# Low-part product of the attention scores over 128 rows instead of 64

**Trace summary.** One profiled execution on the slowest core, in us unless ns is written; L12 is line 12 of the kernel. 1 busy time (PEld: TensorE's weight loads), 2 busy tenths in 40 slices (PEclk: granted clock), 3 DMA queues, 4 the chain that ended last, 5 costly groups with the idle time before them and its releaser, 6 DMA issues.

```text
span 1317.4 us, 16274 instructions
## 1 busy us (share of the span) xinstructions
PE 1282.8 (97%) x6057; PEld 1050.7 (80%) x6065; DVE 715.6 (54%) x994; ACT 448.8 (34%) x699; POOL 90.6 (7%) x124
## 2 busy tenths in 40 slices
PE   7999999999999999999999999999999999999995
PEld 6888888888888777776768887888888888888884
DVE  5544444444485754565544557654764444444446
ACT  4222222222245643354443315442332222222221
POOL 2000000000051100000010021001300000000004
PEclk9999999999999999999999999999999999999998
DMA  7433333333327322112144214313343333333311
GB/s 233 135 96 96 96 96 96 96 96 96 96 84 205 86 62 78 48 49 63 50 138 134 96 48 150 116 55 96 97 128 96 96 96 96 96 96 96 96 48 64
DMA packets 163130, 128.03 MB, mean 97 GB/s; under 512 B 5121, under 2 KB 150545, under 8 KB 163089
## 3 DMA queue, kind: packets, MB, share of 16 engines
q1 hardware_dynamic: 159872, 116.44, 29.7%
q0 software_dynamic: 3008, 11.01, 2.5%
q10 hardware_dynamic: 208, 0.01, 0.0%
HBM read 123.25 MB, written 4.19 MB: 97 GB/s over the span
## 4 chain that ended last, share of the span: by engine, by line
PE 92%; DVE 3%; POOL 2%; DMA 1%; ACT 1%; issue 1%; SPq 0%; DVEq 0%; POOLq 0%; ACTq 0%
PE bank L598 19%; PE bank L600 19%; PE bank L599 19%; PE banks_scores L598 9%; PE banks_scores L600 9%; PE banks_scores L599 9%; PE bank L878 2%; PE banks_scores L830 2%; PE bank L860 1%; PE banks_scores L829 1%; DVE ring_lo L1404 1%; PE bank L616 1%; DVE stats L1436 1%; DMA raw<-in_ffn_w_gate 1%; DVE xT_lo L1404 1%
## 5 line engine op out<-in xcount | busy, mean ns | idle before, releaser
L1404 DVE TENSOR_TENSOR ring_lo<-raw,ring_hi 128x1024 fp32r<-128x1024 f32 x215 | 261.1, 1235 | 126.0 <-ACT ring_hi L1088 125.7
L598 PE MATMUL bank<-xT_hi,ring_hi 128*128 128x512 f32 (+1 forms) x728 | 280.2, 385 | 4.3 <-DVE ring_lo L1404 2.1
L1088 ACT ACTIVATE ring_hi<-raw 128x1024 fp32r<-128x1024 f32 x215 | 221.5, 1056 | 179.8 <-DMA raw<-in_ffn_w_up 90.2
L599 PE MATMUL bank<-xT_lo,ring_hi 128*128 128x512 f32 (+1 forms) x728 | 277.4, 381 | 0.0
L600 PE MATMUL bank<-xT_hi,ring_lo 128*128 128x512 f32 (+1 forms) x728 | 277.4, 381 | 0.0
L598 PEld LDWEIGHTS bank<-xT_hi,ring_hi 128*128 128x128 f32 x728 | 137.8, 189 | 31.4 <-issue 3.3
L600 PEld LDWEIGHTS bank<-xT_hi,ring_lo 128*128 128x128 f32 x728 | 137.8, 189 | 26.3
L599 PEld LDWEIGHTS bank<-xT_lo,ring_hi 128*128 128x128 f32 x728 | 138.0, 190 | 25.0
L598 PE MATMUL banks_scores<-xT_hi,ring_hi 128*128 128x512 f32 (+1 forms) x368 | 140.0, 380 | 0.0
L600 PE MATMUL banks_scores<-xT_hi,ring_lo 128*128 128x512 f32 (+1 forms) x368 | 139.8, 380 | 0.0
L599 PE MATMUL banks_scores<-xT_lo,ring_hi 128*128 128x512 f32 (+1 forms) x368 | 139.7, 380 | 0.0
(11 more groups left out here) (273 smaller groups left out, 1785.2 us busy)
## 6 DMA issues: line engine op xcount, KB each, us to landing
raw<-in_ffn_w_gate SPq DMA_DIRECT2D x44, 512.0 KB, 4.7
raw<-in_ffn_w_up SPq DMA_DIRECT2D x44, 512.0 KB, 4.2
raw<-in_ffn_w_down SPq DMA_DIRECT2D x44, 512.0 KB, 3.3
raw<-in_mix_w_in SPq DMA_DIRECT2D x34, 512.0 KB, 3.9
raw<-in_mem_w_k SPq DMA_DIRECT2D x8, 512.0 KB, 4.0
raw<-in_mix_w_out SPq DMA_DIRECT2D x8, 512.0 KB, 3.2
raw<-in_mem_w_v SPq DMA_DIRECT2D x8, 512.0 KB, 3.3
raw<-in_mem_w_q SPq DMA_DIRECT2D x8, 512.0 KB, 4.6
```

The source lines that it names most:

```text
L598: pe.matmul(dst, hi, mhi, start=start, stop=False)
L599: pe.matmul(dst, hi, mlo, start=False, stop=False)
L1088: nc.scalar.activation(dst, src, copy).then_inc(unit_hi, 1)
L1404: nc.vector.tensor_tensor(dst, src, hi.bitcast(F32), ALU.subtract).then_inc(done, 1)
```

**Starting point.**

| | before |
|---|---|
| times of 3 runs | 1318.60, 1319.51, 1319.72 us |
| span of the profiled execution | 1317.4 us |
| TensorE busy | 1282.8 us (97%) |
| VectorE busy | 715.6 us (54%) |
| ScalarE busy | 448.8 us (34%) |
| GpSimd busy | 90.6 us (7%) |
| chain that ended last, share of TensorE | 92% |
| products of L830 | 64, from 458.1 to 673.9 us |

**Computes.**

```python
# sliding window with sinks: a query chunk of 64 sees its own chunk and the one before
s = jnp.einsum('bcqhgd,bckhd->bchgqk', qc, kb).astype(jnp.float32) * (d ** -0.5)
...
# forgetting attention (FoX), in blocks of 128 queries, causal
s = jnp.einsum('bqhd,bkhd->bhqk', qi, k).astype(jnp.float32) * scale
s = s + ci[..., None] - cT[:, :, None, :]
s = jnp.where(kpos[None, :] <= qpos[:, None], s, NEG_INF)
p = jax.nn.softmax(s, axis=-1)
```

**Modification.** The low-part product reads all 128 rows of the query tile and of the low keys. For the sliding-window heads `ks_ll` already held the same low keys in both halves. For the FoX heads `k_low` held them in the half `own` alone; the other half is now filled with zeros once, at the start. For the sliding-window heads the product then also adds low x low; for the FoX heads it adds zero.

```diff
@@ -545,6 +545,9 @@
             step(nc.gpsimd.affine_select(out=mask_c[:, :], in_=mask_c[:, :], compare_op=ALU.is_ge, fill=NEG, base=0,
                                          pattern=[[-1, P]], channel_multiplier=1))
 
+            for e in range(2):
+                _, other = rows_of(e)
+                step(nc.gpsimd.memset(k_low[other, e, :].bitcast(F32), 0.0))
             step(nc.gpsimd.memset(pick[:, :, :], 0.0))
@@ -823,11 +826,10 @@
                 pe.wait_ge(stack_lo, H + 1)
-                own, _ = rows_of(H)
 
                 def logits(dst, tok, keys, hh, low, stop):
                     pe.matmul(dst, q_st[:, H % 2, tok], hh[:, keys], start=False, stop=False)
-                    return pe.matmul(dst, q_st[own, H % 2, tok], low[own, keys], start=False, stop=stop)
+                    return pe.matmul(dst, q_st[:, H % 2, tok], low[:, keys], start=False, stop=stop)
```

**Forecast.** TensorE was taken to bound the kernel in the score stages; 16 x 0.22 + 48 x 0.28 = 17 us saved gave 1302.5 us, range 1299 to 1307 us, faster 0.95.

**After the run.** Faster: a run takes 1.4% less time than it did.

| | before | after |
|---|---|---|
| median time | 1319.62 us | 1302.34 us |
| lowest and highest of 4 runs | 1318.60, 1322.29 us | 1301.87, 1306.20 us |
| span of the profiled execution | 1317.4 us | 1304.4 us |
| from the first window product with `mask_s` to the last product with the FoX values | 228.4 us | 210.5 us |

The ratio of after to before over all runs is 0.9861, 95% interval 0.9838 to 0.9884. By the medians alone it is 17.3 us less. The profiled execution of after is the slowest of its four (1306.20 us), so its span shows only 13.0 us of it. Outside it nothing became shorter: the stage starts at 461.7 us instead of 458.4, and from its end to the end of the span it is 632.2 us instead of 630.6.

The account below looks back on a forecast made before the run.

Parts of the forecast that it names:

- TensorE sets the pace of the stage: Sixteen score stages, about 458 to 690 us: TensorE, busy for all of a 117.80 us stretch, bounds; its savings reach the end.
- The 64-row product is fenced on both sides, and 128 rows take the fence away: Low-part product of each score block: with 128 rows a block of 256 keys falls from 0.64 to 0.36 us.
- The sum: All 64 score blocks: 16 of 128 columns save 0.22 us each, 48 others 0.28 us, 17 us in total.
- The softmax keeps its margin: Between score stages: the next head's stacked queries stay ready some 2 us before the scores that read them.
- The added rows and zero fills are free: Added rows cost no columns; two zero fills run on GpSimd in the first microseconds, where it then idles.
- The clock might fall with twice the active rows: Rival, score stage: granted clock a tenth lower over 230 us costs 23 us, ending at 1325.5 us; slower given 0.02.
- Nothing would move if the gaps came from the switch between fp32r and bf16: Rival, low-part product: the type switch, not the shape, causes the gaps; 1319.5 us; within 0.2% given 0.03.

**Why the prediction was right.**

The main cause of the measured 17.3 us is the time that TensorE lost at both ends of each 64-row product that stood between 128-row products: 0.28 us for each of 64 products, 17.9 us in the attention stage, which runs from the first window product with the mask to the last product with the FoX values and took 228.4 us before and 210.5 after. It was forecast as 17 us and 1302.5 us; measured were 1302.34 us. The mechanism and its size are shown by the stage; that the median came out within 0.2 us of the forecast is luck, since the kernel before alone had medians from 1319.62 to 1324.15 us in different sets of runs.

- *TensorE sets the pace of the stage.* Right. From 457 to 690 us it is busy for 232.18 of 233 us after the change too, and what its score products saved came out at the end of the stage.
- *The 64-row product is fenced on both sides, and 128 rows take the fence away.* Right. A block of 256 keys went from 0.64 to 0.36 us, 0.09 us of it ahead of the low-part product and 0.19 behind. The weight load of the low-part product, which had started together with its matmul, now starts 0.12 us ahead of it. With all low-part products kept at 64 rows but a head's four issued together, the stage took 216.4 us, 12.0 less than before, and with two groups of two 221.0 us, 7.4 less: it is the change between the shapes that costs, not the 64-row product by itself. The page "TensorEngine Tiling (Array Packing)" of the Trainium skill says under Key Properties that a change of tiling mode drains TensorE, and lists 64x128 beside 128x128 as a mode of its own under Available Configurations. The traces here agree in that time is lost at both ends of a stay in 64 rows between 128-row products, some 0.28 us; they do not show the drain itself.
- *The sum.* Right in total and for each block: 0.28 us was expected for long blocks and 0.22 for blocks of 128 columns; FoX blocks gained 0.29, 0.27 and 0.23 us at 384, 256 and 128 columns. With 128 rows in the window heads alone the stage was 9.2 us shorter, with the FoX heads alone 8.7, together the 17.9 of the whole. The single steps were not as priced: 0.12 us was taken for each of a block's three products, and in the window head they start 0.04, 0.20 and 0.12 us apart; only their sum is the 0.36 us of the forecast.
- *The softmax keeps its margin.* Right in the head looked at: its queries were ready 1.9 us ahead of its scores, 2.1 before. The margin is not of that size everywhere: the weight load of the first head's scores waited 0.4 us for VectorE's low part of the queries, before the change and after it.
- *The added rows and zero fills are free.* Right. A load took 0.19 instead of 0.18 us and was hidden; the fills took 1.10 us, with 7.76 us of waiting behind them.
- *The clock might fall with twice the active rows.* It did not: 1.00 granted from 457 to 690 us in both traces. *Nothing would move if the gaps came from the switch between fp32r and bf16.* That switch is still in every block, and the gaps are gone.

The profile after has a span of 1304.4 us, 13.0 less, not 17. The stage itself gives 17.9. Of the difference, 3.3 us lie ahead of it (it starts at 461.7 instead of 458.4 us). Some 2.1 us of them are there by 35 us: the same VectorE instruction of the weight preparation starts at 34.7 us instead of 32.6, and from 20 to 30 us TensorE's granted clock was 0.83, where before it was 1.00. The rest comes around 400 to 430 us: from 400 to 410 us, with the DMA engines 0.91 busy, TensorE was busy for 7.67 us at a granted clock of 0.83, where before it was busy for 9.03 us at 1.00. Another 1.6 us lie behind the stage. The other three runs of after took 1301.87 to 1302.49 us, some 4 us less than the profiled one; no trace of them shows where.

**What to carry to other kernels.**

Where products of 64 rows alternate with products of 128 on a busy TensorE, look at the starts. If the weight load of a product begins together with its matmul and not ahead of it, though nothing was waited for, suspect a change of shape; here it cost time at both ends, and nearly the same for 128, 256 and 384 columns (0.23, 0.27 and 0.29 us). Fill the unused rows, with a second copy that the arithmetic wants or with zeros written once, if the product is otherwise of the same shape. If the rows can't be filled, issue the short products side by side, which brought 12.0 of the 17.9 us here. Reading fewer rows saved no time here: a product of 256 columns took 0.12 us from start to start with 128 rows, and at best the same 0.12 us with 64 rows, inside a group of four.

**What the runs showed of the hardware.**

- A 64-row product of 256 columns next to 128-row products cost 0.28 us more than a 128-row one, 0.09 us at the entry and 0.19 at the exit.
- A stay of four 64-row products cost more than that of a single one, 0.37 us against 0.28, with two products to a stay 0.33 us: in a group of four the first two steps inside took 0.17 and 0.16 us and only the third 0.12.
- A weight load of 64 rows took 0.18 us, one of 128 rows 0.19.
- The kernel before spread from 1318.37 to 1325.48 us over the runs beside the experiments, more than the 1318.60 to 1322.29 us of the first ones. Differences under 5 us between runs of different sets say little here, while the stage inside the trace had the same 216.4 us in both kernels with one group of four for each head.
